# Decode keys and queries spread over the partitions by POOL instead of TensorE, and Toeplitz matmuls in four column strips

## The chip, the core and the metric

One core of a Trainium2 chip runs the whole program. The time is the device time of one execution in microseconds, the median of several runs. The engines are TensorE (PE), VectorE (DVE), ScalarE (ACT), GpSimd (POOL) and SyncE (SP, which here only issues weight loads). Each has its own queue; they meet at semaphores.

## The reference

One inference step of a two-layer decoder trunk for a prompt of 256 tokens and for 8 samples of one token each (264 columns together), D_MODEL 1024, float32. Each layer adds three gated branches and then an MLP:

```
u, z, xbc, dt, q, k, v, g, gates = split(rmsnorm(h) @ w_in)
branch A: S5, 64 groups of 16 channels, complex diagonal state, GELU, GLU
branch B: SSD, 16 heads of 64, state 128, depthwise conv on x/B/C, chunked scan
branch C: retention, 4 heads, keys of 128, values of 256, rotary
h += (sum_i sigmoid(gate_i) * branch_i) @ w_out;  h += relu(rmsnorm(h) @ up)**2 @ down
```

For the decode samples the two recurrent branches are, for each sample b, `S = a * S + v k^T` and `y = S q`. The state of a sample is 1024 rows by 128 columns (8 blocks of 128 partitions) in either branch; k and q have 128 values for each of 4 groups, and each of them is needed along the free dimension on all 128 partitions, since k and q come out of the projection with their 128 values down the partitions. All states are outputs.

## The kernel before, in words

Activations lie transposed: 8 blocks of 128 channels by 264 tokens. A projection "unit" is 8 output blocks, each 8 matmuls of 128x128 by 264 columns into one of PSUM banks 0 to 3 (L542); ScalarE (for most units) or VectorE drains the block, and block b may start when block b-4 is drained (`bank_free`). SyncE streams the weights through a ring of four 1 MB chunks. Everything small goes through banks 4 to 7 in "fills": a list of names (`mixer_fills`, L150 to L168) gives each fill its bank in turn; `open_fill` waits until the last fill of the bank is drained, `close_fill` signals that it is filled, `filled` and `drained` are what the other engines wait for. The order of work is written out by hand for each engine: `unit(..., before=f)` calls f(b) ahead of block b, so small work is placed between blocks.

The units of a layer in order: u, x0, x1, qk, v, g, z, s5a, s5b, gate0, reto, gate2, gate1, ssdo, wo, then the MLP.

S5 prompt part: `s5_toeplitz(hf)` (L597) makes, for 16 channel pairs of a half, a 32x128 product from two matmuls (L604, L606) whose stationary side has 32 columns. Four results share a fill K{hf}{i}. ScalarE copies them into `toep` (`keep_toeplitz`, L1072), and `s5_outputs(hf)` (L610, L620 to L623) uses them with the scanned states. The first half lies ahead of block 0 of g and its outputs ahead of block 4; the second half ahead of blocks 2 and 5 of z. The first outputs also wait for the scan (`scan_done`, VectorE L1594, after POOL's 32 scan steps and VectorE's rotary).

Decode samples: states n = 0 to 7 are the retention's, 8 to 15 the SSD's. For each, TensorE transposes a column broadcast along the free dimension, four for the keys (fill rkb or skb) and four for the queries (rqb or sqb), L640, so that each row of PSUM holds the key or the query. ScalarE's `outer_products(n)` (L1116) first issues the load of state n+1, which waits until the store of n-2 has landed (three places, `dec`), then multiplies the keys in PSUM by eight value columns (L902), then issues the store of n-1. VectorE's `advance(n)` (L1670) does the eight state updates (L1677) and eight reductions against the queries in PSUM (L1683). The retention's samples lie ahead of blocks of s5a and s5b (`RET_SAMPLE_AT`), four SSD samples ahead of blocks 1, 3, 5 and 7 of reto, four ahead of blocks 0, 2, 4 and 6 of gate2. ScalarE drains a block only behind the sample work written ahead of it.

SSD prompt part, in reto: ahead of block m TensorE runs the outputs of head pair m-1 (`head_outputs`, L795 and L797, two strips of 64 columns), scores (L686, L687) and decays (L780) for later heads. ScalarE makes exponentials for two heads when the outputs before are filled (L1240), POOL multiplies each by the masked scores (L1995, one instruction for a head, 16 in a layer), and the head's outputs wait for that (`exp_masked`). POOL also adds pairs of squares (L1987) for the group norms, ahead of L747 in gate0 and gate1.

## Time and profile before

| | us |
|---|---|
| median of 3 runs | 1626.98 |
| lowest, highest | 1625.12, 1629.21 |
| the profiled execution | 1624.7 |
| its span, first to last instruction | 1622.7 |

| engine | busy us | share |
|---|---|---|
| PE matmul | 1582.9 | 98% |
| PE weight load | 1348.8 | 83% |
| DVE | 747.1 | 46% |
| ACT | 446.5 | 28% |
| POOL | 144.3 | 9% |

[...] The granted TensorE clock is full (0.997 in the mean). Busy time of an engine says how much it did, not what it was waited for; that is read from the idle time ahead of an instruction and what ended it, in brackets.

### The profile page before, as it was taken

To read this page: it belongs to the slowest core of one execution; us is meant where nothing else is said; L and a number is where in the kernel's file an instruction comes from. 1 tells how busy PE (TensorE), PEld (TensorE's weight loads), DVE (VectorE), ACT (ScalarE), POOL (GpSimd) and SP (SyncE) were. 2 spreads that over 40 slices of the span, in tenths; PEclk is the share of its full clock that TensorE was granted. 3 is DMA by queue.
4 is the path that set the end of the run, shared out by engine and by line. 5 is a ranking of instruction groups with operands and counts; after the bars stand their busy time and mean duration, and the time that the engine had idled before them with its cause. 6 is when DMAs were issued, how large, how long until landed. Compare 5 with 4: busy or idle time off the path is not lost.

```text
span 1622.7 us, 20688 instructions
## 1 busy us (share of the span) xinstructions
PE 1582.9 (98%) x8006; PEld 1348.8 (83%) x8006; DVE 747.1 (46%) x2246; ACT 446.5 (28%) x1171; POOL 144.3 (9%) x260
## 2 busy tenths in 40 slices
PE   7999999999999999999999999999999999999998
PEld 5788889788778888888888988888887888888887
DVE  3968972646666223460127468527466642111001
ACT  2125343533334121200001352363323332111001
POOL 0004700001210000000000073000003000000000
PEclk9999999999999999999999999999999999999999
DMA  9524422476376448544444253335834844444441
GB/s 271 148 84 130 133 79 78 137 229 207 123 207 182 147 151 182 137 130 150 137 155 147 88 154 110 103 91 170 260 110 145 253 138 152 143 155 140 146 155 53
DMA packets 293685, 239.75 MB, mean 148 GB/s; under 512 B 31870, under 2 KB 292590, under 8 KB 293374
## 3 DMA queue, kind: packets, MB, share of 16 engines
q1 hardware_dynamic: 208816, 197.89, 39.8%
q10 hardware_dynamic: 84772, 40.55, 9.1%
q8 instruction: 63, 1.03, 0.3%
q14 instruction: 34, 0.28, 0.1%
HBM read 217.69 MB, written 20.99 MB: 147 GB/s over the span
## 4 chain that ended last, share of the span: by engine, by line
PE 81%; DVE 13%; DMA 2%; ACT 2%; issue 1%; ACTq 1%; DVEq 0%
PE psum L542 54%; PE psum L860 14%; PE psum L566 2%; DVE arena L1677 2%; DMA out_new_ret_s<-arena 2%; ACT arena L902 2%; PE psum L640 1%; PE psum L621 1%; PE psum L623 1%; DVE arena L1604 1%; DVE arena L1683 1%; PE psum L620 1%; PE psum L510 1%; PE psum L604 1%; PE psum L606 1%
## 5 line engine op out<-in xcount | busy, mean ns | idle before, releaser
L542 PE MATMUL psum<-arena 128*128 128x264 f32 x4864 | 1105.2, 386 | 0.0
L542 PEld LDWEIGHTS psum<-arena 128*128 128x128 f32 x4864 | 918.5, 190 | 162.6 <-issue 0.8
L902 ACT ACTIVATE arena<-psum 128x264 f32<-128x264 f32 (+14 forms) x490 | 191.7, 414 | 429.3 <-PE psum L542 285.1
L860 PE MATMUL psum<-arena 128*128 128x264 f32 x1024 | 229.6, 385 | 0.0
L860 PEld LDWEIGHTS psum<-arena 128*128 128x128 f32 x1024 | 193.8, 189 | 34.9
L902 ACT ACTIVATE arena<-arena 128x264 f32<-128x264 f32 (+1 forms) x48 | 33.3, 694 | 262.8 <-DVE arena L1910 219.8
L1677 DVE SCALAR_TENSOR_TENSOR arena<-arena 128x128 f32<-128x128 f32 x256 | 71.5, 351 | 67.5 <-ACT arena L902 67.5
L1897 DVE SCALAR_TENSOR_TENSOR arena<-psum,rstd 128x264 f32<-128x264 f32 x64 | 27.5, 433 | 160.2 <-PE psum L542 159.9
L1910 DVE TENSOR_TENSOR arena<-arena,psum 128x264 f32<-128x264 f32 x16 | 6.9, 430 | 197.4 <-PE psum L860 197.4
L902 ACT ACTIVATE arena<-psum,arena 128x128 f32<-128x128 f32 x256 | 69.5, 387 | 48.2 <-DMA out_new_ret_s<-arena 36.3
L1318 ACT ACTIVATE arena<-arena 128x264 f32<-128x264 f32 x64 | 27.1, 425 | 190.5 <-DVE arena L1897 186.1
L905 ACT ACTIVATE arena<-psum 128x264 f32<-128x264 f32 x96 | 37.8, 396 | 124.8 <-PE psum L542 124.7
L1683 DVE CUSTOM_DVE_ANT_0 arena<-arena,psum 128x128 f32<-128x128 f32 x256 | 55.9, 285 | 1.1
L1987 POOL TENSOR_TENSOR arena<-arena 128x264 f32<-128x264 f32 x16 | 16.0, 1014 | 436.9 <-ACT arena L1216 352.0
L1604 DVE SCALAR_TENSOR_TENSOR arena<-arena 128x288 f32<-128x288 f32 x96 | 50.8, 530 | 3.4
L1967 POOL TENSOR_TENSOR arena<-arena 128x128 f32<-128x128 f32 x64 | 34.1, 532 | 174.7 <-DVE arena L1594 169.8
L1526 DVE RECIPROCAL arena<-arena 128x264 f32<-128x264 f32 x16 | 28.8, 1799 | 40.3 <-ACT arena L999 40.3
L1995 POOL TENSOR_TENSOR arena<-arena 128x384 f32<-128x384 f32 x32 | 31.6, 1010 | 140.8 <-ACT arena L1240 140.8
L1693 DVE SCALAR_TENSOR_TENSOR arena<-arena 128x264 f32<-128x264 f32 x16 | 7.8, 490 | 76.8 <-ACTq L1093 76.8
L640 PE MATMUL psum<-arena 128*128 128x128 f32 x256 | 34.6, 277 | 8.8 <-DVE small L1683 8.8
L640 PEld LDWEIGHTS psum<-arena 128*128 128x128 f32 x256 | 29.0, 137 | 13.5 <-DVE small L1683 10.0
L1955 POOL MEMSET arena<- 128x256 f32 x2 | 0.7, 362 | 397.4 <-PE psum L542 397.4
(235 smaller groups left out, 1275.3 us busy)
## 6 DMA issues: line engine op xcount, KB each, us to landing
arena<-in_w_in SPq DMA_DIRECT2D x80, 1024.0 KB, 5.4
arena<-in_w_mlp_up SPq DMA_DIRECT2D x32, 1024.0 KB, 5.4
arena<-in_w_mlp_down SPq DMA_DIRECT2D x32, 1024.0 KB, 5.1
arena<-in_w_s_out SPq DMA_DIRECT2D x16, 1024.0 KB, 5.5
arena<-in_state_ret ACTq DMA_DIRECT2D x16, 512.0 KB, 5.3
out_new_ret_s<-arena ACTq DMA_DIRECT2D x16, 512.0 KB, 5.5
arena<-in_state_ssd ACTq DMA_DIRECT2D x16, 512.0 KB, 4.3
arena<-in_w_ret_out SPq DMA_DIRECT2D x8, 1024.0 KB, 5.1
```

The lines of the kernel that those rows point to most:

```text
L542: mm = pe.matmul(banks[b % 4][:, 0:TOK], ring[:, c, k, (b % 2) * P:(b % 2) * P + P], rhs[:, k, :], start=(k == 0), stop=(k == 7))
L566: mm = pe.matmul(o[:, j * 72:(j + 1) * 72], gw[:, ri, m, :], u4[:, m, 8:80], start=True, stop=True)
L640: mm = pe.transpose(o[:, j * P:(j + 1) * P], column(j).to_broadcast([P, P]), ident)
L860: mm = pe.matmul(banks[(2 * j + b) % 4][:, 0:TOK], ring[:, c, k, b * P:(b + 1) * P], hid[:, 8 * c + k, :], start=(c == 0 and k == 0), stop ...
L902: return nc.scalar.activation(out, in_, ACT.Copy, scale=scale)
L905: return nc.scalar.activation(out, in_, ACT.Tanh, scale=scale)
L1526: chain.link(V.reciprocal(dst, src))
L1604: ins = V.scalar_tensor_tensor(y, xc[:, k, tap:tap + CONV_OUT], prm[:, wt:wt + 1], y, ALU.mult, ALU.add)
L1677: chain.step(V.scalar_tensor_tensor(st, st, factor(blk, b), outer[:, b % 2, blk, :], ALU.mult, ALU.add))
L1683: ins = V.tensor_tensor_reduce(outer[:, b % 2, blk, :], dec[:, place, blk, :], bank(f"{pfx}qb{b}")[:, c:c + P], 1.0, 0.0, ALU.mult, ALU.ad ...
L1967: G.tensor_tensor(both.rearrange("p w i m -> p w (i m)"), a8w, now, ALU.mult)\
L1995: G.tensor_tensor(ex[:, hd % 2, :], ex[:, hd % 2, :], sc[:, (hd // 4) % 2, :], ALU.mult)\
```

## The change

Before gelu, VectorE copies the eight token columns of keys and queries of both branches into two compact tiles (`picked`). TensorE transposes them with two transposes into one fill, "rows"; row (b, k) then holds 128 values of sample b. ScalarE copies it out, stores it to a scratch tensor in memory, and loads it back twice so that partitions 0, 32, 64 and 96 hold two samples each, 2048 values a partition. For state n POOL runs one `partition_broadcast` of 1024 values (four keys, four queries) from its partition to all 128 into `kq`, of which there are two for each branch. ScalarE's outer products and VectorE's reductions read `kq` in SBUF. New counters `spread`, `outer_ready` and `advanced` take the place of the bank semaphores. All spreads of L640 go. On POOL the broadcasts 0 to 7 come after the S5 scan, 8 and 9 ahead of the first mask, 10 behind mask 9, 11 behind mask 13, and 12 to 15 behind mask 15.

The Toeplitz matmuls of a half write four strips of 32 partitions of one bank (`tile_position`), the strip changing with every matmul, in one fill K{hf}; ScalarE makes the same number of copies out of it but starts when all are done.

Some semaphores are counted on over both layers instead of being one for each layer (`PER_LAYER`); that moves nothing.

```diff
-        + [f for b in range(8) for f in (f"rkb{b}", f"rqb{b}")] + [f"rn{h}" for h in range(4)]
+        + [f"rn{h}" for h in range(4)]
...
+        rows = view(O_STOUT + 640, 2, P, p1=64)
+        picked = [small[:, 0:64], view(O_PRM + PR_VS, 64)]
+        rows4 = [arena[0:P:32, o:o + 2 * NB * P] for o in (O_SC, O_QK)]
+        kq = [view(O_VW, 2, NB, P), view(O_DTS, 2, NB, P)]
...
+                        o = open_fill(f"K{hf}")
                         for i in range(4):
-                            nm = f"K{hf}{i}"
-                            o = open_fill(nm)
-                            for j in range(4):
-                                lm = 4 * i + j
-                                pe.matmul(o[0:32, j * P:(j + 1) * P], bblk[:, 0, lm, :],
-                                          eb[:, 0, lm, 0:4, :].rearrange("p a b -> p (a b)"), start=True, stop=False)
-                                mm = pe.matmul(o[0:32, j * P:(j + 1) * P], bblk[:, 1, lm, :],
-                                               eb[:, 1, lm, 0:4, :].rearrange("p a b -> p (a b)"), start=False, stop=True)
-                            close_fill(mm, nm)
+                            for ri in range(2):
+                                for j in range(4):
+                                    lm = 4 * i + j
+                                    mm = pe.matmul(o[32 * j:32 * j + 32, i * P:(i + 1) * P], bblk[:, ri, lm, :],
+                                                   eb[:, ri, lm, 0:4, :].rearrange("p a b -> p (a b)"),
+                                                   start=(ri == 0), stop=(ri == 1), tile_position=(0, 32 * j))
+                        close_fill(mm, f"K{hf}")
...
+                    def sample_rows():
+
+                        pe.wait_ge(s["picked"], PER_LAYER["picked"] * (lyr + 1))
+                        o = open_fill("rows")
+                        pe.transpose(o[0:64, 0:P], picked[0], ident)
+                        close_fill(pe.transpose(o[0:64, P:2 * P], picked[1], ident), "rows")
...
-                        if m % 2:
-                            spread_ssd(m // 2)
...
-                    unit("gate2", xn, before=lambda b: spread_ssd(4 + b // 2) if b % 2 == 0 else None)
+                    unit("gate2", xn)
...
+                    def keep_rows():
+                        filled(act, "rows")
+                        is_drained(copy(rows, bank("rows")[0:64, 0:2 * P].rearrange("p (a b) -> p a b", a=2)), "rows")
+                        drained(act, "rows")
+                        act.dma_start(scratch[lyr].rearrange("w b k n -> (b k) w n"), rows)\
+                           .then_inc(s["rows_out"], 16)
+
+                    def load_rows():
+                        for w in range(2):
+                            act.dma_start(rows4[w], scratch[lyr, w].rearrange("(q b) k n -> q (b k n)", q=4))\
+                               .then_inc(s["rows_in"], 16)
...
                         if n < 15:
                             load_state(n + 1)
-                        filled(act, f"{pfx}kb{b}")
+                        act.wait_ge(s["spread"], PER_LAYER["spread"] * lyr + n + 1)
                         if n >= 2:
-                            drained(act, f"{'rs'[(n - 2) // 8]}qb{(n - 2) % 8}")
+                            advanced(n - 1)
...
+                    def spread_row(n):
+                        if n == 0:
+                            pool.wait_ge(s["rows_in"], PER_LAYER["rows_in"] * (lyr + 1))
+                        elif n == 8:
+                            filled(pool, "sc")
+                        if n >= 2 and n % 8 >= 2:
+                            pool.wait_ge(s["advanced"], PER_LAYER["advanced"] * lyr + n - 1)
+                        q, o = n % 8 // 2, (O_SC, O_QK)[n // 8] + n % 2 * NB * P
+                        G.partition_broadcast(kq[n // 8][:, n % 2, :, :].rearrange("p k n -> p (k n)"),
+                                              arena[32 * q:32 * q + 1, o:o + NB * P]).then_inc(s["spread"], 1)
+                        pool.wait_ge(s["spread"], PER_LAYER["spread"] * lyr + n + 1)
+
+                    pool.wait_ge(s["newst_ready"], 1)
+                    for n in range(8):
+                        spread_row(n)
                     add_pairs("retsq")
+                    pool.wait_ge(s["pair_sums"], PER_LAYER["pair_sums"] * lyr + 4)
+                    spread_row(8)
+                    spread_row(9)
...
+                        if hd in (9, 13, 15):
+                            pool.wait_ge(s["exp_masked"], PER_LAYER["exp_masked"] * lyr + hd + 1)
+                        if hd in (9, 13):
+                            spread_row(10 + (hd - 9) // 4)
+                    for n in range(12, 16):
+                        spread_row(n)
                     add_pairs("ssdsq")
```

The order of POOL's instructions in layer 0 before, from the pair sums of the retention to those of the SSD (L1987: pair sums, L1995: the 16 masks):

```order
L1987 TENSOR_TENSOR arena<-arena 128x264 [waits retsq_0] x4
L1995 TENSOR_TENSOR arena<-arena 128x384 [waits bank_drained2,exp_ready]
L1995 TENSOR_TENSOR arena<-arena 128x384 [waits exp_ready] x3
L1995 TENSOR_TENSOR arena<-arena 128x384 [waits bank_drained2,exp_ready]
L1995 TENSOR_TENSOR arena<-arena 128x384 [waits exp_ready] x3
L1995 TENSOR_TENSOR arena<-arena 128x384 [waits bank_drained1,exp_ready]
L1995 TENSOR_TENSOR arena<-arena 128x384 [waits exp_ready] x3
```

[...]

```order
L2025 TENSOR_TENSOR arena<-arena 128x384 [waits bank_drained0,exp_ready]
L2025 TENSOR_TENSOR arena<-arena 128x384 [waits exp_ready]
L2010 ISA
L2010 ISA arena<-arena 128x1024 [waits advanced,exp_masked]
L2025 ISA
L2025 TENSOR_TENSOR arena<-arena 128x384 [waits exp_ready,spread]
L2025 TENSOR_TENSOR arena<-arena 128x384 [waits exp_ready]
L2025 TENSOR_TENSOR arena<-arena 128x384 [waits bank_drained1,exp_ready]
L2025 TENSOR_TENSOR arena<-arena 128x384 [waits exp_ready]
L2010 ISA
L2010 ISA arena<-arena 128x1024 [waits advanced,exp_masked]
L2025 ISA
```

[...] Of bare ISA rows a layer has ten, in pairs around each group of broadcasts; the kernel before has one beside the program's first row, ahead of the first scan step.

TensorE in layer 0 before, ahead of block 3 of reto (L795 and L797: outputs of head pair 2, L686 and L687: scores, L780: decays, L640: the two fills of a sample, L542: the block):

```order
L797 MATMUL psum<-arena 64x128
L686 MATMUL psum<-arena 128x256 [waits bank_drained1]
L687 MATMUL psum<-arena 128x128
L780 MATMUL psum<-arena 128x128 [waits bank_drained2]
L780 MATMUL psum<-arena 128x128 x3
L640 MATMUL psum<-arena 128x128 [waits bank_drained3]
L640 MATMUL psum<-arena 128x128 x3
L640 MATMUL psum<-arena 128x128 [waits bank_drained0]
L640 MATMUL psum<-arena 128x128 x3
L542 MATMUL psum<-arena 128x264 [waits act_drained]
```

The same place in the changed kernel (L790 and L792 are the outputs, L775 the decays, L549 the block):

```order
L790 MATMUL psum<-arena 64x256 [waits exp_masked]
L792 MATMUL psum<-arena 64x128
L686 MATMUL psum<-arena 128x256 [waits bank_drained0]
L687 MATMUL psum<-arena 128x128
L775 MATMUL psum<-arena 128x128 [waits bank_drained1]
L775 MATMUL psum<-arena 128x128 x3
L549 MATMUL psum<-arena 128x264 [waits act_drained]
```

Eight transposes and two waits for banks are gone there; the banks' turns shift.

## Rows read from the trace of the kernel before

**Rows 1.** The page, part 1: busy time, share of the span, instructions
```profile
PE 1582.9 (98%) x8006; PEld 1348.8 (83%) x8006; DVE 747.1 (46%) x2246; ACT 446.5 (28%) x1171; POOL 144.3 (9%) x260
```

**Rows 2.** Waits of TensorE: us in total, times, longest
```profile
PE psum L640 <- DVE small L1683: 8.8, 5, 2.2
PE psum L686 <- DVE small L1683: 4.3, 4, 1.1
...
PE psum L620 <- DVE arena L1594: 0.6, 1, 0.6
```

**Rows 3.** Lines of TensorE by form: busy, mean ns, idle before
```profile
L640 PE MATMUL psum<-arena 128*128 128x128 f32 x256 | 34.6, 277 | 8.8 <-DVE small L1683 8.8
```

**Rows 4.** DMA issues (KB, us to landing), and a store in the chain
```profile
out_new_ret_s<-arena ACTq DMA_DIRECT2D x16, 512.0 KB, 5.5
...
arena<-in_consts SPq DMA_DIRECT2D x1, 2004.0 KB, 15.3
...
337.02 8.00 DMA out_new_ret_s<-arena
```

**Rows 5.** Timeline (start, us) of s5b, both layers: blocks, block 4's drain
```profile
360.65 21.62 PE L542 MATMUL psum<-arena 128*128 128x264 f32 x96
...
375.42 0.37 ACT L905 ACTIVATE arena<-psum 128x264 f32<-128x264 f32 x1
...
1154.59 21.63 PE L542 MATMUL psum<-arena 128*128 128x264 f32 x96
...
1165.85 0.37 ACT L905 ACTIVATE arena<-psum 128x264 f32<-128x264 f32 x1
```

**Rows 6.** Timeline of TensorE in layer 0, from sc through reto; gate1's block 3
```profile
409.42 1.93 PE L759 MATMUL psum<-arena 16*128 16x17 f32 x16
...
421.50 0.78 PE L795 MATMUL psum<-arena 128*64 128x256 f32 x4
...
440.99 0.66 PE L795 MATMUL psum<-arena 128*64 128x256 f32 x4
...
441.80 0.65 PE L780 MATMUL psum<-arena 128*128 128x128 f32 x4
...
450.14 3.74 PE L542 MATMUL psum<-arena 128*128 128x264 f32 x16
453.81 0.66 PE L795 MATMUL psum<-arena 128*64 128x256 f32 x4
...
465.31 0.66 PE L795 MATMUL psum<-arena 128*64 128x256 f32 x4
...
510.06 7.15 PE psum L542 x32
```

**Rows 7.** Timeline of TensorE, Toeplitz of half 0, layer 0
```profile
195.28 0.41 PE L604 MATMUL psum<-arena 128*32 128x128 f32 x2 [1.42 <-DVE arena L1638]
...
202.39 14.57 PE L542 MATMUL psum<-arena 128*128 128x264 f32 x64
```

**Rows 8.** Timeline of layer 1: end of the scan, first outputs
```profile
1004.41 1.23 DVE L1594 TENSOR_TENSOR arena<-arena 128x1024 f32<-128x1024 f32 x1
...
1012.42 0.34 PE L620 MATMUL psum<-arena 128*128 128x72 f32 x2
```

**Rows 9.** Timeline of POOL, layer 0: a memset, masks, a pair sum
```profile
48.36 0.36 POOL L1955 MEMSET arena<- 128x256 f32 x1 [47.92 <-PE psum L542]
...
419.62 1.96 POOL L1995 TENSOR_TENSOR arena<-arena 128x384 f32<-128x384 f32 x2 [39.94 <-ACT arena L1240]
...
442.59 2.01 POOL L1995 TENSOR_TENSOR arena<-arena 128x384 f32<-128x384 f32 x2 [3.65 <-ACT arena L1240]
...
503.15 0.85 POOL L1987 TENSOR_TENSOR arena<-arena 128x264 f32<-128x264 f32 x1 [1.67 <-ACT arena L1262]
```

**Rows 10.** Timeline of ScalarE: a load of its function table
```profile
388.08 1.28 ACT L999 ACT_TABLE_LOAD   x1
```

More of the change, by code:

```diff
@@ L154, in mixer_fills @@
         head + [f"V{i}" for i in range(16)] + [f"tail{i}" for i in range(4)]
[L155 to L156 removed]
+        + [f for hf in range(2) for f in ([f"K{hf}"] + [f"Y{hf}{i}" for i in range(4)])]
+        + ["nss", "nsp", "dt", "rows"]
         + [f"rv{i}" for i in range(4)]
         + ["rs0", "rs1", "rk0", "rk1", "ry0", "rs2", "ry1", "rs3", "ry2", "ry3", "rst0", "rst1"]
[L159 removed]
+        + [f"rn{h}" for h in range(4)]
         + ["sc"] + [f"sv{i}" for i in range(4)] + ["sb0", "sb1"]
@@ L163, in mixer_fills @@
                                          + ([f"ss{(m + 1) // 2}"] if m % 2 and m < 7 else [])
-                                         + ([f"sa{m + 1}"] if m < 7 else [])
-                                         + ([f"skb{m // 2}", f"sqb{m // 2}"] if m % 2 else []))] + ["sy7"]
-        + [f for b in range(4, 8) for f in (f"skb{b}", f"sqb{b}")] + [f"sn{h}" for h in range(4)]
+                                         + ([f"sa{m + 1}"] if m < 7 else []))] + ["sy7"]
+        + [f"sn{h}" for h in range(4)]
         + ["sst0", "sst1", "n2"]
@@ L615, in s5_outputs @@
                             o = open_fill(nm)
-                            drained(pe, f"K{hf}{i}")
+                            if i == 0:
+                                drained(pe, f"K{hf}")
                             for j in range(4):
@@ L732, in mixer @@
                                    lambda tb, b: btok[:, tb, (b // 2) * P:(b // 2 + 1) * P])
-                    def ret_sample(unit_name):
-                        def at_block(b):
-                            if (unit_name, b) in RET_SAMPLE_AT:
-                                spread_ret(RET_SAMPLE_AT[unit_name, b])
-                        return at_block
-                    unit("s5a", u, ready="gelu_done", before=ret_sample("s5a"))
-                    unit("s5b", u, before=ret_sample("s5b"))
+                    unit("s5a", u, ready="gelu_done")
+                    unit("s5b", u)
                     def group_means(pfx, groups=range(4)):
@@ L1072, in keep_toeplitz @@
                     def keep_toeplitz(hf):
-                        for i in range(4):
-                            filled(act, f"K{hf}{i}")
-                            src = bank(f"K{hf}{i}")[0:32, :].rearrange("p (j c) -> p j c", j=4)
+                        filled(act, f"K{hf}")
+                        for j in range(4):
+                            src = bank(f"K{hf}")[32 * j:32 * j + 32, :].rearrange("p (i c) -> p i c", i=4)
                             for r in range(LIFT):
-                                ins = copy(toep[32 * r:32 * r + 32, 4 * i:4 * i + 4, 32 * r:P], src[:, :, 0:P - 32 * r])
-                            is_drained(ins, f"K{hf}{i}")
+                                ins = copy(toep[32 * r:32 * r + 32, j:16:4, 32 * r:P], src[:, :, 0:P - 32 * r])
+                        is_drained(ins, f"K{hf}")
                     def keep_outputs(hf):
@@ L1157, in in_z @@
                             act.wait_ge(s["newst_ready"], 1)
-                            for i in range(4):
-                                filled(act, f"K1{i}")
+                            filled(act, "K1")
                         elif b == 2:
@@ L1166, in mixer @@
                     keep_s5_states()
+                    keep_rows()
                     for i in range(4):
@@ L1670, in advance @@
                     def advance(n, factor):
-                        pfx, b, place = "rs"[n // 8], n % 8, n % 3
-                        drained(dve, f"{pfx}kb{b}")
+                        b, place, queries = n % 8, n % 3, 0 if n < 8 else 4
+                        dve.wait_ge(s["outer_ready"], PER_LAYER["outer_ready"] * lyr + n + 1)
                         dve.wait_ge(s[f"dec_in{place}"], 16 * (n // 3 + 1))
```

74 lines of the change are left out of this document (35 added, 39 removed).

## The prediction

> **What bounds the kernel now.** I read the page's first part, TensorE's lines by form and its waits, then the two stretches of a layer in which the decode samples are worked on, engine by engine. TensorE is busy for 98% of the span and POOL for 9% [rows 1]. TensorE's waits are short; the largest sum on one line is 8.8 us, at the spreads of L640, for VectorE's last use of a query bank, and the scores of L686 lose 4.3 us the same way [rows 2]. So every TensorE instruction taken out is worth its time, as long as nothing else is late at the next place where TensorE listens to another engine. The question is which of those places have room. E3, E5 and E7 stand for the ends of the outputs of head pairs 3, 5 and 7 in reto.
>
> **Part 1, the spreads that leave TensorE.** 256 transposes of 128x128, 34.6 us busy [rows 3]. A pair of fills holds TensorE for about 0.9 us with its overlaps; there are 32 pairs, 16 in each layer: 8 in s5a and s5b, 4 in reto, 4 in gate2.
>
> In s5a and s5b the removal gives at most 8 x 0.9 = 7.2 us and the 2.2 or 4.4 us of waits. But there ScalarE is paced by state transfers: it loads state n+1 only when the store of n-2 has landed, and it drains TensorE's blocks behind that. In layer 0 such a store took 8.0 us [rows 4], and block 4 of s5b was drained only at 375.8 us, while TensorE wanted its bank at 360.65 + 5 x 3.58 = 378.5 us [rows 5]. That is 2.7 us of room, less 0.9 us for the two new DMA issues that ScalarE does ahead of the first state. If the stores stay as slow, layer 0 keeps 1.8 us; if they land as the median, it keeps all it can use, 9 us. I take 3, near the row. In layer 1 the drain came at 1166.2 us and the bank was wanted at 1154.59 + 17.9 = 1172.5 us [rows 5]; room 6.3 us, and some transfers there waited for TensorE, so I take 7. Together -10 us.
>
> In reto, the steps with a spread lose 0.9 us of transposes each and, in three of four, 1.1 us of waiting (E3 to the end of the outputs of pair 5 is 441.80 to 454.62 us, 12.8 us, of which 1.9 go [rows 6]). That is 4 x 0.9 + 3 x 1.1 = 6.9 us for a layer, and 4 x 0.9 = 3.6 us in gate2: 10.5 us.
>
> **Part 2, Toeplitz in four strips.** One half takes 202.39 - 195.28 = 7.1 us for 64 instruction records, 0.11 us each [rows 7]. The trace has two strips side by side: the outputs of a head pair, four records of 256 columns and four of 128, last from 440.99 to 441.80 us [rows 6], 0.81 us where one after the other they would take 4 x 0.22 + 4 x 0.11 = 1.3 us. Two strips thus give 38% off. Four give between nothing (7.1 us) and three quarters off (1.8 us). I take 3.8 us off, a little more than half. Of four halves (two in each layer) the first of layer 0 gives nothing: TensorE already waits 0.6 us for VectorE's scan (L1594) four blocks later [rows 2]. In layer 1 that scan starts its last step at 1004.41 us and TensorE comes at 1012.42 us [rows 8], so there it counts. 3 x 3.8 = -11.4 us.
>
> **Part 3, what is added on TensorE, VectorE and ScalarE.** Two transposes for the sample rows in each layer, 0.5 us in all; two small copies on VectorE, ahead of that scan in layer 0, 0.5 us. The store to memory and the loads back come between 296 and 313 us, and the first state update was at 321 us, so they hide but for the issue time already counted. +1.0 us.
>
> **Part 4, what is added on POOL, and where it is waited for.** The broadcast of 1024 columns is in no row. A memset of a quarter of the columns took 0.36 us, which is the lower bound and by its rate 1.4 us for 1024; a mask of 384 columns with two inputs took 0.98 us, by its rate 2.6 us, the upper bound [rows 9]. I take 1.3 us, near the memset's rate, since a broadcast too has one stream to write. The 32 of them are cheap. [...] Bounds: a table load on ScalarE, 1.28 us [rows 10], and the largest transfer, 15.3 us [rows 4]. [...] I take L = 7.5 us.
>
> [...]
> - Before mask 0: the sc bank is filled at 411.3 us; two broadcasts and a load put mask 0 at 414.0 + L instead of 419.6 us [rows 6, 9]. The outputs of pair 0, which began at 421.50 us just behind the masks, move by all of it. Loss L - 5.6 = 1.9 us.
> - After mask 9: masks 8 and 9 end 2.8 us behind E3 [rows 6, 9]. Then load, broadcast, load, masks 10 and 11 (2.0), the tail of the outputs (0.45): E5 = E3 + 6.55 + 2L. Without it E5 would be E3 + 12.8 - 1.9 = E3 + 10.9. Loss 2L - 4.35 = 10.65 us.
> - After mask 13, the same against E5 to E7, 454.62 to 466.12 us, 11.5 less 2.0: loss 2L - 2.95 = 12.05 us.
>
> Behind mask 15 one more load holds back state 12 by about L - 0.6. Before, the pair sum for gate1's block 3 was ready at 504.0 us [rows 9] and used by the mean ahead of that block, which began at 510.06 us [rows 6]; 6.1 us of room. TensorE now comes 3.6 us sooner in the stretch. Some 1.7 us are taken up by transfers that were waited for anyway: loss 6.9 - 1.7 + 3.6 - 6.1 = 2.7 us.
> Sum for a layer: 1.9 + 10.65 + 12.05 + 2.7 - 10.5 = +16.8 us, twice +33.6 us.
>
> **Sum.** 33.6 - 10 - 11.4 + 1.0 = +13.2 us on the profiled execution's 1624.7 us (span 1622.7 and 2.0 around it): 1637.9. That execution lies 2.3 us below the median of the runs, 1627.0, so I say 1640. The sum rises by 12 us for each us of L above 5.6; it crosses no change at L = 6.4 us.
>
> The trace shows no load by itself. [...]
>
> **The rivals.**
> - *Short loads, the room swallows them.* The transfer median of 5.5 us taken for L [rows 4]: losses of 0, 6.65, 8.05 and 0.7 us, less 10.5: +4.9 us a layer, sum -11, 1616 us. [...] Against it: each pair of loads is in series with a broadcast. A still shorter load, 1.28 us as a table, would leave all of the savings, -41 us, 1586 us; nothing speaks for it but that row. Faster, 0.22 in all. [...]
> - *Even.* L near 6.4 us, or somewhat better strips: 1622 to 1632 us. 0.14.
> - *Long loads beside weight traffic.* 10 us each: losses 4.4, 15.65, 17.05 and 5.2 us, less 10.5, +31.8 us a layer, +43 in all, 1670 us. For it: stores in these stretches took 8.0 us against 5.5. 0.12.
> - *The strips don't run beside each other.* The change then doesn't do what it says of them: +11.4 us on my sum, 1652 us. Against it: the two strips of rows 6. 0.10.
> - *My forecast*, 1632 to 1650 us: 0.42.
>
> A measurement of this kernel tells about 0.3% (5 us) from no change. Above 1632 us lie 0.42 + 0.12 + 0.10 = 0.64 slower, 0.14 same, 0.22 faster. The range of 8 in 10 leaves out the tails of very short and very long loads: 1614 to 1664 us; the forecast's own range is 1632 to 1650.
>
> **What would show it.** In reto, TensorE at the lines of L795 and L797 waits for POOL's mask, some 10 us twice and 1 to 3 us once in a layer, and POOL has gaps of about L around its lone broadcasts, with nothing in them. TensorE's busy time falls by about 35 us for the spreads and by as much as the strips overlap, while its idle time rises by more. In s5a and s5b TensorE has new waits for ScalarE's drains. The half of Toeplitz takes 3 to 4 us. The first g part of layer 0 is as long as before. The forecast is wrong if the gaps around POOL's broadcasts are under 6 us, if masks are late without TensorE being late, or if the states in s5a and s5b keep up with TensorE.

## The result and the profile after

| | before, us | after, us |
|---|---|---|
| median of 3 runs | 1626.98 | 1656.22 |
| lowest, highest | 1625.12, 1629.21 | 1652.65, 1661.15 |
| profiled execution, span | 1624.7, 1622.7 | 1661.15, 1659.2 |

The changed kernel is slower by 29 us, a ratio of 1.018 (95%: 1.014 to 1.022). The forecast was 1640 us. It was right in sign, and the time lies inside the range of 8 in 10 (1614 to 1664 us), but above the forecast's own 1632 to 1650 us; of the change it had less than half, 13 us of 29. The profiled execution is the slowest of the three, 5 us above their median.

The page of the changed kernel, busy time and granted clock; before, [rows 1] had 1582.9 and 144.3 us. The granted clock was 0.997 in the mean before and is 0.968 now:

```profile
PE 1566.3 (94%) x7754; PEld 1324.7 (80%) x7754; DVE 758.4 (46%) x2250; ACT 453.6 (27%) x1173; POOL 185.4 (11%) x292
...
PEclk9999969999969999999999999999998899999999
```

TensorE has 252 instructions less and shorter Toeplitz halves, but is busy only 17 us less, since some of its work runs at about half the clock (0.50 to 0.54, below). The trace has two records for each float32 matmul (4864 at L542 before, for 2432) and one for each transpose (256 at L640, for 256); so 16 records of L542 are one output block. 32 of them took 7.15 us [rows 6], 3.58 us a block. Its waits, the answer to [rows 2] (who waits, for whom, sum, times, longest):

```profile
PE psum L790 <- POOL arena L2025: 44.1, 5, 11.4
PE psum L549 <- ACT arena L898: 12.6, 6, 4.9
...
PE psum L627 <- DVE arena L1604: 6.2, 1, 6.2
```

The waits for the query bank are gone. In their place stand masks (POOL, L2025), drains of blocks in s5a and s5b (ScalarE, L898) and the scan (VectorE, L1604). Reto of layer 0 on TensorE, the answer to [rows 6]:

```profile
431.93 0.62 PE L790 MATMUL psum<-arena 128*64 128x256 f32 x2 [0.64 <-POOL arena L2025]
...
456.27 3.74 PE L549 MATMUL psum<-arena 128*128 128x264 f32 x16
471.34 1.55 PE L790 MATMUL psum<-arena 128*64 128x256 f32 x3 [11.33 <-POOL arena L2025]
...
493.92 1.56 PE L790 MATMUL psum<-arena 128*64 128x256 f32 x3 [10.41 <-POOL arena L2025]
```

And POOL in the same stretch, the answer to [rows 9]:

```profile
450.88 2.00 POOL L2025 TENSOR_TENSOR arena<-arena 128x384 f32<-128x384 f32 x2 [1.62 <-ACT arena L1250]
459.03 1.30 POOL L2010 PARTITION_BROADCAST arena<-arena  x1 [6.15 <-ACT arena L1250]
470.21 1.94 POOL L2025 TENSOR_TENSOR arena<-arena 128x384 f32<-128x384 f32 x2 [9.88 <-issue]
474.45 2.00 POOL L2025 TENSOR_TENSOR arena<-arena 128x384 f32<-128x384 f32 x2 [2.30 <-ACT arena L1250]
482.24 1.30 POOL L2010 PARTITION_BROADCAST arena<-arena  x1 [5.79 <-ACT arena L1250]
492.79 1.95 POOL L2025 TENSOR_TENSOR arena<-arena 128x384 f32<-128x384 f32 x2 [9.24 <-issue]
500.52 2.81 POOL L2010 PARTITION_BROADCAST arena<-arena  x2 [5.79 <-issue]
```

Between masks and broadcasts lie gaps with nothing in them: 5.8 to 6.2 us ahead of a broadcast, 9.2 to 9.9 us ahead of a mask behind a lone broadcast (9.1 and 10.1 in layer 1). "ACT" as the releaser of the 6.15 us gap misleads: that is the exponential for a later mask. What broadcast 10 waits for had come by 452.9 us, VectorE's update of state 8 and POOL's own mask 9. The trace has records MODIFY_POOL_CONFIG at 453.07 us, 0.2 us behind that mask, and at 460.26 us, where the broadcast ends; the gaps follow them. Such records stand in pairs at every switch of POOL between tensor operations and broadcasts, 40 for the 20 switches of both layers, and one pair ahead of the first scan step, which every kernel here has. In number and place they match the bare ISA rows of the orders. What POOL does in the gaps no run shows. TensorE in g of layer 0, the answer to [rows 7]:

```profile
197.71 1.96 PE L611 MATMUL psum<-arena 128*32 128x128 f32 x64 [1.45 <-DVE arena L1648]
199.60 14.57 PE L549 MATMUL psum<-arena 128*128 128x264 f32 x64
...
220.37 0.70 PE L627 MATMUL psum<-arena 128*128 128x72 f32 x2 [6.20 <-DVE arena L1604]
...
240.93 21.23 PE L549 MATMUL psum<-arena 128*128 128x264 f32 x88
```

A Toeplitz half lasts 1.96 us instead of 7.1. TensorE then stands 6.20 us for the scan, and the S5 outputs that follow take from 220.37 to 240.93 us, 20.6 us; before they took 11.4 (217.6 to 229.0). The granted clock says why (start:end, length, PE busy, ..., PEclk):

```profile
214.00:220.40 6.40, 0.20 (x2) 0.03 (x1) 6.19 (x7) 0.68 (x2) 0.00 (x0) 0.69 0.54 165
220.40:241.00 20.60, 20.60 (x97) 20.60 (x97) 1.42 (x4) 0.00 (x0) 0.00 (x0) 0.50 0.00 1
460.00:471.30 11.30, 0.01 (x1) 0.00 (x0) 0.00 (x0) 2.72 (x9) 1.42 (x3) 0.59 0.55 159
471.30:476.20 4.90, 4.86 (x17) 3.50 (x18) 2.41 (x4) 0.94 (x2) 2.60 (x3) 0.54 0.00 0
...
493.90:500.10 6.20, 6.18 (x18) 4.32 (x19) 3.70 (x20) 0.00 (x0) 0.83 (x1) 0.53 0.01 3
```

TensorE stood still from 214.2 to 220.37 us. In that wait its granted clock was 1.00 up to 216 us and 0.50 from 217 us on, and the work behind the wait was done at 0.50; behind the two waits in reto it was 0.54 and 0.53.

The same ledger for every run is the best single view here, in us: when TensorE starts the first block of a unit, less when it started it in the kernel before. A step's cost is the difference between two columns.

| profiled run | L0 v | g | z | s5a | gate0 | reto | gate2 | gate1 | L1 v | g | z | s5a | gate0 | reto | gate2 | gate1 |
|---|---|---|---|---|---|---|---|---|---|---|---|---|---|---|---|---|
| after | +2.4 | -2.8 | +13.3 | +7.8 | +8.9 | +9.7 | +29.2 | +28.4 | +28.5 | +23.3 | +23.3 | +17.6 | +17.4 | +18.3 | +37.3 | +36.5 |
| strips_only | +1.1 | -4.2 | +12.1 | +6.9 | +6.1 | +6.1 | +6.1 | +6.1 | +6.2 | +1.0 | +1.0 | -4.2 | -5.9 | -5.9 | -5.9 | -5.9 |
| spreads_only | +1.3 | +1.3 | +1.7 | +1.3 | +0.3 | +2.2 | +19.3 | +17.8 | +18.5 | +18.5 | +18.5 | +18.1 | +17.3 | +18.1 | +34.4 | +32.9 |
| early | +3.6 | -1.6 | +15.0 | +9.4 | +2.7 | +3.5 | +3.1 | +0.6 | +0.6 | -4.6 | -4.6 | -10.3 | -16.7 | -15.9 | -18.9 | -21.4 |
| late | +1.9 | -3.3 | -4.2 | -7.7 | -12.5 | -10.7 | +5.1 | +4.4 | +4.5 | -0.7 | -0.7 | -4.2 | -10.5 | -8.7 | +7.1 | +6.1 |
| one_pair | -1.4 | -6.6 | +9.6 | +4.0 | -2.8 | -1.2 | +5.9 | +3.4 | +3.5 | -1.8 | -1.8 | -7.4 | -5.2 | -5.2 | +4.0 | +1.5 |
| four | +1.6 | -3.6 | +12.9 | +7.4 | -2.8 | -2.1 | +16.7 | +15.3 | +15.4 | +10.2 | +10.2 | +4.6 | -4.8 | -3.2 | +13.1 | +12.5 |
| prune_ret | +1.6 | +1.6 | +1.6 | +1.0 | -1.9 | -1.9 | -1.9 | -1.9 | -1.8 | -1.8 | -1.8 | -2.4 | -4.2 | -4.2 | -4.2 | -4.2 |
| fill | +2.1 | -3.1 | +13.2 | +7.6 | +6.9 | +7.8 | +25.8 | +23.2 | +23.3 | +18.1 | +18.1 | +12.5 | +12.9 | +14.8 | +33.2 | +31.0 |
| memset_mid | +1.3 | -3.9 | +12.5 | +6.9 | +7.2 | +8.9 | +3.3 | +0.8 | +0.9 | -4.3 | -4.3 | -9.9 | -10.5 | -9.7 | -14.7 | -17.3 |
| fill_g | -0.2 | -5.4 | -0.2 | -5.4 | -6.2 | -6.1 | -6.1 | -6.1 | -6.1 | -11.4 | -11.4 | -16.6 | -18.3 | -18.0 | -18.0 | -18.0 |
| all_pe | +0.7 | -4.5 | -5.4 | -8.5 | -10.9 | -10.9 | -10.9 | -10.9 | -10.7 | -15.9 | -15.9 | -17.4 | -17.4 | -17.4 | -17.4 | -17.4 |
| all | -0.2 | -5.4 | -6.3 | -9.8 | -19.6 | -19.0 | -25.4 | -27.9 | -27.9 | -33.1 | -33.1 | -36.6 | -45.8 | -45.8 | -51.8 | -54.3 |

It holds one execution of each kernel, and some kernels differ from run to run by more than a step of it: the twelve runs of late lie 13.7 us apart, the six of memset_mid 15.4, the six of fill 14.9, but the six of four only 4.4 and the four of all 3.9. The strips' steps repeat within 0.5 us from kernel to kernel; those from s5a to gate0 do not, and single ones of 5 us there are weak evidence.

### The profile page after: what moved, and what is told of

It is laid out like the page before. It is cut to its first block, busy times and chain, and to the rows that moved or that the text cites. A ratio compares the mean times of both kernels' runs of the same rounds, so it can differ in the third digit from the quotient of the medians.

```text
span 1659.2 us, 20260 instructions
## 1 busy us (share of the span) xinstructions
PE 1566.3 (94%) x7754; PEld 1324.7 (80%) x7754; DVE 758.4 (46%) x2250; ACT 453.6 (27%) x1173; POOL 185.4 (11%) x292
## 4 chain that ended last, share of the span: by engine, by line
PE 73%; DVE 13%; DMA 5%; issue 3%; ACT 3%; ACTq 2%; POOL 1%; DVEq 0%; POOLq 0%
PE psum L549 48%; PE psum L853 14%; DMA out_new_ret_s<-arena 4%; ACT arena L895 2%; PE psum L573 2%; DVE arena L1691 1%; PE psum L628 1%; PE psum L630 1%; PE psum L627 1%; DVE arena L1695 1%; PE psum L517 1%; PE psum L790 1%; DVE arena L1614 1%; DVE arena L1565 1%; ACTq L941 1%
## 5 line engine op out<-in xcount | busy, mean ns | idle before, releaser
L549 PE MATMUL psum<-arena 128*128 128x264 f32 x4864 | 1112.9, 389 | 15.7 <-ACT arena L898 12.6
L549 PEld LDWEIGHTS psum<-arena 128*128 128x128 f32 x4864 | 925.2, 191 | 186.2 <-issue 13.3
L895 ACT ACTIVATE arena<-psum 128x264 f32<-128x264 f32 (+12 forms) x492 | 191.8, 413 | 406.9 <-PE psum L549 266.3
L853 PEld LDWEIGHTS psum<-arena 128*128 128x128 f32 x1024 | 193.7, 189 | 34.9
L895 ACT ACTIVATE arena<-arena 128x128 f32<-128x128 f32 (+2 forms) x304 | 111.5, 437 | 363.5 <-DVE arena L1922 219.8
L1691 DVE SCALAR_TENSOR_TENSOR arena<-arena 128x128 f32<-128x128 f32 x256 | 75.3, 366 | 63.8 <-ACT arena L895 63.8
L2010 POOL PARTITION_BROADCAST arena<-arena x32 | 42.0, 1312 | 418.5 <-DMA arena<-sample_rows 225.1
L898 ACT ACTIVATE arena<-psum 128x264 f32<-128x264 f32 x96 | 37.4, 392 | 98.6 <-PE psum L549 98.5
L790 PE MATMUL psum<-arena 128*64 128x256 f32 x64 | 17.4, 466 | 44.3 <-POOL arena L2025 44.1
L1695 DVE CUSTOM_DVE_ANT_0 arena<-arena 128x128 f32<-128x128 f32 x256 | 57.1, 290 | 1.1
L790 PEld LDWEIGHTS psum<-arena 128*64 128x64 f32 x64 | 5.5, 152 | 51.2 <-issue 49.9
L2025 POOL TENSOR_TENSOR arena<-arena 128x384 f32<-128x384 f32 x32 | 31.5, 1005 | 81.9 <-issue 45.9
L1839 DVE SCALAR_TENSOR_TENSOR arena<-arena,psum 128x256 f32<-128x256 f32 x16 | 7.7, 478 | 70.2 <-PE psum L792 70.2
```

What stands on the lines that cost most here:

```text
L549: mm = pe.matmul(banks[b % 4][:, 0:TOK], ring[:, c, k, (b % 2) * P:(b % 2) * P + P], rhs[:, k, :], start=(k == 0), stop=(k == 7))
L790: pe.matmul(o[64 * h2:64 * h2 + 64, 0:SEQ], vtok[:, 0, hc:hc + HEAD_DIM], ex[:, h2, 0:SEQ], start=True, stop=False)
L853: mm = pe.matmul(banks[(2 * j + b) % 4][:, 0:TOK], ring[:, c, k, b * P:(b + 1) * P], hid[:, 8 * c + k, :], start=(c == 0 and k == 0), stop ...
L895: return nc.scalar.activation(out, in_, ACT.Copy, scale=scale)
L898: return nc.scalar.activation(out, in_, ACT.Tanh, scale=scale)
L1691: chain.step(V.scalar_tensor_tensor(st, st, factor(blk, b), outer[:, b % 2, blk, :], ALU.mult, ALU.add))
```

## The experiments

Medians are beside runs of the kernel before on the same chip (1627.2 to 1627.9 us). Theory A: POOL's switches between tensor operations and broadcasts make the masks late, and a long wait of TensorE is followed by half a clock. The expectations call a switch a change of POOL's code. That it is code that changes was my estimate and is not shown; the traces show the MODIFY_POOL_CONFIG records and the gaps behind them.

### strips_only and spreads_only: the change in its two parts

The strips' lines of the diff put into the kernel before, and taken out of the kernel after.

> The kernel before, with the Toeplitz matmuls in four strips and nothing else of the change. Theory A (a wait lowers TensorE's clock): a half lasts about 1.9 us instead of 7.1, so 5.2 us less at three of four places; in layer 0 the first half only lengthens the wait for VectorE's scan ahead of block 4 of g from 0.6 to about 6 us, and behind that wait the granted clock falls to half, so that the outputs there last about 20 us instead of 11.4. Sum -15.6 + 9.5 = -6 us, about 1621 us. Theory B (the low clock in g has to do with the broadcasts or the picked columns): no dip here, -15.6 us, about 1611 us.

> The changed kernel with the Toeplitz matmuls as before, so the broadcasts alone. Theory A: no wait of over 2 us in g of layer 0 and the clock stays full there; the strips' net -6 us are missing, so about 1662 us against 1656 of the changed kernel, and all of the slowdown is in reto with its two waits of 10 to 11 us for POOL in each layer. Theory B: the dip in g stays, and the time is 1656 + 15.6 = 1672 us.

Measured: strips alone 1619.15 us (ratio 0.996, 0.994 to 0.997), with the dip (granted clock 0.50 in 218.6 to 239.0 us); spreads alone 1657.90 us (1.019, 1.017 to 1.020), without it (1.00 in 217 to 230 us), ledger flat in g. Theory A had 1621 and 1662 us, theory B 1611 and 1672; with the dip where the strips are and none where they are not, B falls. The strips alone gain 8.7 us and the spreads alone lose 30. On top of the spreads the strips gain 1.7 us only, which was not followed up.

### early: no broadcast between the masks

```
-        kq = [view(O_VW, 2, NB, P), view(O_DTS, 2, NB, P)]
+        kq = [view(O_VW, 2, NB, P), view(O_DTS, 2, NB, P), view(O_G, 2, NB, P)]
...
-                    spread_row(8)
-                    spread_row(9)
+                    for n in range(8, 12):
+                        spread_row(n)
...
-                        if hd in (9, 13):
-                            spread_row(10 + (hd - 9) // 4)
```

> The changed kernel with the broadcasts of states 10 and 11 put right behind those of 8 and 9, ahead of the first mask, into two more places (the space of g, free by then): POOL changes between broadcasts and tensor operations 6 times in a layer instead of 10 and never between the masks. Theory A (changes of POOL's code make the masks late, and the half clock behind each long wait comes on top): the two long waits in reto go, 11.3 and 10.4 us and 3 us of slow clock behind each in both layers, and what the spreads saved shows; first mask up to 2.6 us later. About -20 us a layer, 1656 - 40 = 1616 us. Theory C (without them TensorE waits for state transfers or ScalarE instead): half of it is left, about 1636 us, with waits for ScalarE or VectorE of several us in reto.

Measured: 1603.27 us (ratio 0.986, 0.984 to 0.988), even below the expectation and 25 us faster than before. POOL of this run:

```profile
414.33 5.47 POOL L2017 PARTITION_BROADCAST arena<-arena  x4 [29.17 <-PE psum L757]
427.62 1.94 POOL L2032 TENSOR_TENSOR arena<-arena 128x384 f32<-128x384 f32 x2 [7.82 <-issue]
...
449.32 2.00 POOL L2032 TENSOR_TENSOR arena<-arena 128x384 f32<-128x384 f32 x2 [1.62 <-ACT arena L1253]
456.55 1.96 POOL L2032 TENSOR_TENSOR arena<-arena 128x384 f32<-128x384 f32 x2 [5.23 <-ACT arena L1253]
```

One switch, a gap of 7.82 us (6.83 in layer 1), is left ahead of the masks; from there on masks wait only for ScalarE's exponentials. Reto costs -0.4 and -3.0 us against before, where it cost +19.5 and +19.0. TensorE's waits for masks fall from 44.1 to 7.0 us. Theory C's waits did not come. Of the 58 us between this profiled run and that of the changed kernel 42 lie in reto; 14 lie between s5a and reto, where the code is the same (see four and prune_ret).

### one_pair: one pair of switches less

The broadcasts of states 10 and 11 both stand behind mask 9, two in a row, and none behind mask 13. POOL then switches 8 times in a layer, not 10: 32 MODIFY_POOL_CONFIG records at switches instead of 40.

```
-                        if hd in (9, 13, 15):
+                        if hd in (9, 15):
...
-                        if hd in (9, 13):
-                            spread_row(10 + (hd - 9) // 4)
+                        if hd == 9:
+                            spread_row(10)
+                            spread_row(11)
```

> [...] If a pair of changes costs what the ledger says (10.4 us of wait and 3 us of slow clock), less 1.3 us since two broadcasts now stand in the first: -12 us a layer, 1632 us, and one long wait of about 12.5 us is left. Rival (the price is one of broadcasts that wait for their state's update, not of code): both waits stay.

Measured: 1627.46 us (ratio 1.000, 0.999 to 1.001). Reto costs +7.1 and +9.2 us. So the steps from two pairs between the masks to one and to none are 12.4 and 7.5 us in layer 0, 9.8 and 12.2 us in layer 1: about 10.5 us a pair. POOL at the pair that is left, 14.6 us of gaps:

```profile
446.82 2.69 POOL L2010 PARTITION_BROADCAST arena<-arena  x2 [5.97 <-issue]
458.15 1.94 POOL L2025 TENSOR_TENSOR arena<-arena 128x384 f32<-128x384 f32 x2 [8.63 <-issue]
```

### memset_mid: the same place, the same waits, a memset for the broadcast

```
-                            spread_row(10 + (hd - 9) // 4)
+                            n = 10 + (hd - 9) // 4
+                            pool.wait_ge(s["advanced"], PER_LAYER["advanced"] * lyr + n - 1)
+                            G.memset(kq[1][:, n % 2, :, :], 0.5).then_inc(s["spread"], 1)
+                            pool.wait_ge(s["spread"], PER_LAYER["spread"] * lyr + n + 1)
```

> The changed kernel with the two broadcasts between the masks (states 10 and 11) replaced by a memset of the same 128x1024 tile at the same place, behind the same waits; the keys and queries of these two states are then a constant. [...] Theory A (the 10 to 11 us waits are changes of POOL's code): they shrink to 1 or 2 us each, 1656 - 45 = about 1611 us. Rival F (what costs is the place: POOL waits there for a state's update, runs 1.3 us more and hands over by semaphore): the waits stay, 1656 us.

Measured: 1601.24 us (ratio 0.984, 0.980 to 0.987); reto costs -5.6 and -5.0 us. Rival F falls.

```profile
449.37 2.00 POOL L2025 TENSOR_TENSOR arena<-arena 128x384 f32<-128x384 f32 x2 [1.62 <-ACT arena L1250]
451.43 0.95 POOL L2032 MEMSET arena<- 128x1024 f32 x1
456.67 1.96 POOL L2025 TENSOR_TENSOR arena<-arena 128x384 f32<-128x384 f32 x2 [4.28 <-ACT arena L1250]
```

The memset follows its mask by less than 0.1 us, no MODIFY_POOL_CONFIG stands between the masks (24 such records at switches in this run instead of 40), and the next mask is on time. The place between the masks costs nothing; the switch between a broadcast and a tensor operation does, 5.8 to 6.2 and 9.1 to 10.1 us there in the changed kernel.

### late and fill_g: the wait for the scan and its half clock

late, on TensorE and the same on ScalarE:

```
-                        elif b == 4:
+                        elif b == 6:
                             s5_outputs(0)
```

> The changed kernel with the first S5 outputs ahead of block 6 of g instead of block 4, on TensorE and ScalarE, so that TensorE has two blocks (7.2 us) more to do before it needs the scan. Theory A: the wait of 6.2 us and the half clock behind it go, about 10 us; 1656 - 16 = 1640 us, and the outputs last 11 us. Rival (the late outputs only move the wait, to z, where ScalarE and VectorE drain them later): 1650 us or more.

Measured: 1634.13 us (ratio 1.004, 1.003 to 1.006), 22 us below the changed kernel. g of layer 0 costs -0.9 us instead of +16.1. The rival is right in small: in z of either layer TensorE now waits 2.05 us for VectorE ahead of the second Toeplitz half. (Another 5 us a layer lie in the retention part, below.)

fill_g, on the kernel of strips_only:

```
+                            for i in range(12 if lyr == 0 else 0):
+                                pe.matmul(o[:, 0:TOK], ident, xn[:, 0, :], start=True, stop=True)
                             pe.wait_ge(s["scan_done"], 2)
```

> The kernel before with strips alone, and in its 5.9 us wait for the scan (layer 0, ahead of the first S5 outputs) 12 matmuls of 264 columns whose result is thrown away, 5.4 us. In the run with strips alone these outputs ran at a granted clock of 0.5, 20.6 us for 11.4. Theory A (the clock falls because TensorE stands still): with the wait filled the clock stays full, and the kernel becomes faster by doing more: 1619 - 9 = 1610 us. Rival (the strips themselves, or the scan and its transfers, go with the low clock): 1619 us, outputs 20.6 us.

Measured: 1609.20 us (ratio 0.989, 0.987 to 0.991), 10 us less than strips_only by doing 12 matmuls more. The first output matmuls in strips_only, then in fill_g behind its added work:

```profile
218.68 0.71 PE L620 MATMUL psum<-arena 128*128 128x72 f32 x2 [5.87 <-DVE arena L1593]
```

```profile
211.39 5.50 PE L613 MATMUL psum<-arena 128*128 128x264 f32 x24
217.42 0.44 PE L624 MATMUL psum<-arena 128*128 128x72 f32 x2 [0.52 <-DVE arena L1597]
```

And the outputs' stretch (columns as above) in strips_only, then in fill_g: the granted clock is 0.50 and 1.00.

```profile
218.60:239.00 20.40, 20.32 (x95) 20.33 (x96) 1.49 (x5) 0.00 (x0) 0.00 (x0) 0.50 0.00 1
```

```profile
219.00:230.50 11.50, 11.50 (x93) 11.26 (x92) 1.48 (x5) 1.38 (x4) 0.00 (x0) 1.00 0.00 0
```

That the clock falls because TensorE stands still is shown here: with a wait of 5.87 us it was 0.50 behind it, with the wait filled down to 0.52 us it was 1.00. The first half of layer 0, strips and outputs together, then costs -5.2 + 5.2 = 0.0 us in the ledger, which is what the prediction gave it.

### fill: the same for the waits in reto

```
+                        for i in range(22 if m in (5, 7) else 0):
+                            pe.matmul(o[:, 0:TOK], ident, xn[:, 0, :], start=True, stop=True)
                         for h2 in range(2):
                             pe.wait_ge(s["exp_masked"], PER_LAYER["exp_masked"] * lyr + 2 * m + h2 + 1)
```

> The changed kernel with 22 more matmuls of 264 columns (their result is thrown away), 9.8 us of work, in each of the two long waits for POOL in reto, ahead of the outputs of head pairs 5 and 7. They add nothing that is needed and fit into waits of 11.3 and 10.4 us. Theory A (a long wait costs its length and then half a clock for 13.7 us): the clock stays full behind them and each stall loses only its length; about 3 us less for each of four, 1656 - 12 = 1644 us. Rival (the slow stretch behind has another cause, such as more transfers at that time): 1656 us or more.

Measured: 1654.11 us (ratio 1.016, 1.013 to 1.018; single runs 1643.6 to 1658.4), no clear gain on the changed kernel. The added work fills the wait (timeline), and the clock stays full behind it (window):

```profile
457.68 9.95 PE L788 MATMUL psum<-arena 128*128 128x264 f32 x44
468.61 0.65 PE L792 MATMUL psum<-arena 128*64 128x256 f32 x2 [0.98 <-POOL arena L2027]
```

```profile
475.00:486.00 11.00, 11.00 (x54) 9.23 (x51) 3.12 (x19) 3.68 (x12) 1.30 (x1) 1.00 0.63 172
```

The ledger from reto to gate1 gives 3.3 us in layer 0 and 2.0 in layer 1, so 5.3 in all, not 12. The price of 12 was wrong: of a slow stretch of 13.7 us the larger part lies inside the wait, where a slow clock costs nothing. Only 4.9 and 6.2 us of work ran at about half the clock in layer 0 (0.54 and 0.53, windows above), which would be some 5 us lost a layer. Not all of that counts either. From the first late outputs to the second it is 22.6 us in the changed kernel and 22.4 in fill: POOL sets when the second come, and what TensorE loses before them makes its second wait shorter. What is left is the stretch behind the second wait, the start of gate2 included.

### four and prune_ret: why the retention part gave nothing back

four adds a fourth place for states 0 to 7:

```
+        def place_of(n):
+            return n % 4 if n < 8 else (n - 8) % 3
+        def dec(n):
+            return stout if place_of(n) == 3 else dec3[:, place_of(n), :, :]
```

> The changed kernel with a fourth place for the retention's states (the space of stout), so that a load waits for the store of four states ago. Theory D (the retention part is paced by stores landing, so that taking the transposes away gave nothing back): ScalarE's waits for out_new_ret_s (about 20 us in a layer) go, and TensorE's waits for its drains in s5a and s5b (12.6 us in all) go nearly whole; 1656 - 10 = 1646 us. Rival (the part is paced by its late start, rows and first broadcast, and by ScalarE's own copies): 1656 us.

> The kernel before with one transpose instead of four in each fill of keys or queries of the retention (groups 1 to 3 get what the bank held): 96 of 128 transposes fewer, 13 us busy in both layers, with all order, banks and transfers as before. Theory D (this part is paced by the transfers of states): at most 3 us less, about 1625 us. My forecast's terms for this part (-3 and -7 us): three quarters, about 1619 us. Rival (TensorE is the bound there): -13 us or more with the waits for the query bank, 1612 us.

Measured: four 1638.26 us (ratio 1.006, 1.005 to 1.008), 18 us below the changed kernel; from s5a to gate0 it costs -10.2 and -9.4 us, the changed kernel +1.1 and -0.2. prune_ret 1622.21 us (0.997, 0.995 to 0.998): -2.9 and -1.8 us in that part, 5 in all, where 13 us of transposes are gone. That is between theory D's 1625 us and the forecast's 1619; four gained more than either side expected. TensorE in s5b of layer 0, ahead of gate0, in the changed kernel and in four:

```profile
360.27 3.84 PE L549 MATMUL psum<-arena 128*128 128x264 f32 x16 [1.41 <-ACT arena L895]
368.10 13.56 PE L549 MATMUL psum<-arena 128*128 128x264 f32 x48 [3.98 <-ACT arena L898]
383.06 3.84 PE L549 MATMUL psum<-arena 128*128 128x264 f32 x16 [1.40 <-ACT arena L898]
```

```profile
354.69 24.75 PE L559 MATMUL psum<-arena 128*128 128x264 f32 x110
```

And what ScalarE waited for in 310 to 390 us, before, after, and in four:

```profile
ACT arena L902 <- DMA out_new_ret_s<-arena: 26.4, 6, 6.3
```

```profile
ACT arena L895 <- DMA out_new_ret_s<-arena: 19.6, 4, 5.8
```

```profile
ACT arena L905 <- DMA out_new_ret_s<-arena: 3.7, 2, 1.9
```

Two things of nearly the same length bound this part before, TensorE's work and the chain load, update, store over three places. To shorten one alone gives little: -2.9 and -1.8 us without the transposes (prune_ret), -2.4 and 0.0 us with a fourth place (all_pe, below). Both together give -10.2 and -9.4 us (four). So theory D holds for the changed kernel, where the stores set the pace, but before they did so only just behind TensorE.

Not settled: with the same code in this part, early and late gained 5 to 7 us a layer there (one_pair in layer 0 alone), and the changed kernel, spreads_only, memset_mid and fill about nothing. The stores of layer 0 landed in 5.4 to 5.9 us (median) in early, late and one_pair and in 6.3 to 7.0 us in the four others, which fits theory D; in layer 1 of one_pair they landed in 5.9 us and nothing was gained. What made them so was not tested, and it may differ from run to run of one kernel.

### all and all_pe: what remains of the idea

all is early, late and four together, with states 8 and 9 spread into g as soon as the norm is done, 10 into stout, 11 into the place of dts. all_pe is the kernel before with strips, late outputs and four places, spreads still on TensorE.

> All that helped so far in one: broadcasts 8 to 11 ahead of mask 0, the first two of them into the space of g already when the norm is done, one into stout, only the last behind the cols bank; the first S5 outputs ahead of block 6 of g; four places for the retention's states; strips as in the changed kernel. By the ledgers of the runs against before: strips 4 x 5.2, about 10 for each retention part, 3 in each reto and 2.5 in each gate2: -52 us, about 1576 us. Rival (ScalarE or VectorE become late once TensorE comes sooner): 1590 us.

> The same without POOL: the kernel before (spreads as transposes on TensorE) with strips, the first S5 outputs ahead of block 6 of g, and four places for the retention's states. -20.8 us for the strips and some 2 us a layer for waits on transfers: about 1602 us. If it comes within 5 us of the run with the broadcasts placed early, taking the transposes off TensorE is worth nothing; by theory A it is 26 us slower.

Measured: all 1571.45 us (ratio 0.966, 0.964 to 0.968); all_pe 1606.76 us (0.988, 0.986 to 0.989). The page of all:

```profile
PE 1537.5 (98%) x7754; PEld 1305.4 (83%) x7754; DVE 767.4 (49%) x2250; ACT 452.9 (29%) x1173; POOL 187.0 (12%) x292
...
PEclk9999999999999999999999999999999999999999
```

It beats the kernel before by 56 us and the changed one by 85 (each by medians); in this run TensorE's waits for masks come to 0.7 us. all_pe is 35 us slower than all, where theory A had 26: that is what the broadcasts on POOL are worth once hardly a mask or a store is waited for. In all_pe the fourth place gave next to nothing (ledger -2.4 and 0.0 us from s5a to gate0): it pays where TensorE no longer sets the pace.

## Why the prediction was right in sign and small by half

Forecast and ledger of the profiled runs, us:

| step of the prediction | forecast | measured |
|---|---|---|
| part 1, retention part: s5a to reto | -3, -7 | +1.9, +0.7 |
| part 2, first Toeplitz half of layer 0, with its outputs | 0 | -5.2 + 16.1 = +10.9 |
| part 2, the three other halves | -11.4 | -5.5 -5.2 -5.7 = -16.4 |
| parts 1 and 4, reto | +17.7 each | +19.5, +19.0 |
| parts 1 and 4, gate2 | -0.9 each | -0.8, -0.8 |
| part 3 and start | +1.0 | +2.4 |
| sum | +13.2 | +36.4 |

The measured column is of the profiled executions, after 5 us above its median and before 2 us below; the medians say +29, and which steps hold the 7 us between cannot be read. The +2.4 stands ahead of v, before anything that the change touches (prune_ret has +1.6 there), so part 3 cost nothing that shows.

- **L, the time at a bare ISA row on POOL (part 4): its double right, nearly to the size.** The sum has L = 7.5 us, one time for each of these rows. No run shows such a time, nor that a load is what takes it; in its place the runs showed, behind the MODIFY_POOL_CONFIG records, gaps of two lengths. Two waits of 11.3 and 10.4 us in a layer where "some 10 us twice" stood, 0.6 us at the first mask. The gaps ahead of broadcasts took 5.8 to 6.2 us and those ahead of masks behind a lone broadcast 9.2 to 9.9, a pair 15 to 16 us; I had 2 x 7.5 = 15.0. L as one number was wrong, its double was right; that the two misses cancel is luck, since nothing in the working told the two apart, and why the gap ahead of masks is longer was not tested. The broadcast itself took 1.30 us, as taken.
- **Gate2 (part 4): the sum right by luck.** The wait of 2.7 us for the pair sum ahead of gate1's block 3 never came (behind the start of gate1 the changed kernel's ledger moves by 0.1 us). The transposes gave 2.5 us there, not 3.6 (memset_mid, early, one_pair), and in the changed kernel gate2 begins at about half the clock (0.53 in 493.9 to 500.1 us), which takes 1.7 us of that back.
- **The step that failed first: "the first of layer 0 gives nothing".** Its wait was foreseen ("TensorE already waits 0.6 us"), but a wait was priced at its length. It grew to 6.2 us, the granted clock fell from 1.00 to 0.50 in it, and 11.4 us of outputs took 20.6. So the half that was to be worth 0 cost 10.9; with the clock kept at 1.00 (fill_g) it is worth 0.0. [Rows 2] and [rows 7] held all of it but the clock, since the kernel before never waits that long there.
- **The step that failed second: "if they land as the median, it keeps all it can use, 9 us. I take 3, near the row", and 7 in layer 1.** The part cost 1.9 and 0.7 us instead. The rows were rightly chosen [rows 4, 5]; the room read from one block's drain, 2.7 and 6.3 us, fits what prune_ret gained in layer 0 (2.9) but not in layer 1 (1.8). Eight states in series each pass through a store, the chain of the stores was nearly as long as TensorE's work before (26.4 us of ScalarE's waits), so spreads taken away alone can give little, in layer 1 far less than 7. The first state also starts later than taken, 14.6 and 14.3 us behind the first block of s5a instead of 10.9, where 0.9 us had been allowed; but early starts it as late and gained 5.9 and 5.6 us up to reto. The difference goes with the landings, whose cause is open.
- **The strips: better than taken.** 1.96 us for 7.1, a factor of 3.6; I had taken 3.3 us. Four strips overlap nearly fully here, a quarter of 7.1 being 1.8 us.
- **Rivals.** Short, even and long loads all spoke of one L; the traces have two gaps, 5.8 to 6.2 and 9.2 to 9.9 us, whose sum is nearly the forecast's 15.0. That strips don't overlap is refuted (1.96 us for 7.1). Of the signs named, the late masks, the drains in s5a and s5b and the gaps came; three of the gaps ahead of broadcasts behind masks 9 and 13 were just under the 6 us that were to refute the forecast, and those behind the broadcasts far above. TensorE's busy time fell by 17 us, not by 35 and more (in the run all, where the granted clock is 0.997 in the mean, it fell by 45). The rival I lacked: a wait with half the clock behind it, 0.50 to 0.54 in the changed kernel.

## What to carry to other kernels

Count POOL's switches between tensor operations and broadcasts, not its instructions: a pair around a lone broadcast cost 15 to 16 us of POOL here, so put broadcasts together and where POOL idles. A wait of TensorE of 6 to 11 us cost its length here, and then some of the work behind it ran at a granted clock of 0.50 to 0.54 (9 us more in one place, 5.3 in four others together), so where work is removed, look at what TensorE meets next. Where state goes through memory in a ring of places, ask whether the landing of its stores sets the pace, or comes close to it, before pricing anything that TensorE saves beside it. And before reading steps of some us from one trace, look how far the runs of one kernel lie apart.

## What the runs showed of the hardware

- At each of POOL's 20 switches between tensor operations and broadcasts the changed kernel has a pair of MODIFY_POOL_CONFIG records. Gaps with nothing in them in reto there: 5.8 to 6.2 us ahead of a broadcast behind masks, 9.1 to 10.1 us ahead of a mask behind a lone broadcast; at the switches between the masks, over all runs that have them, 5.8 to 6.2 and 6.9 to 10.4 us. A memset of 128x1024 (0.95 us) between masks had no such record and no gap ahead of it (0.06 us); the broadcast of 1024 values to 128 partitions took 1.30 us.
- In g of layer 0 TensorE's granted clock was 0.69 in the mean over its 6.2 us wait and 0.50 over the 20.6 us behind it, though TensorE was busy throughout; with 5.5 us of throwaway matmuls in the wait (fill_g) it was 1.00 over the 11.5 us behind.
- Four column strips of 32, changing with every float32 matmul, ran 3.6 times as fast as one: 1.96 us for 7.1, 64 records of 128 columns.
